# Two transformer blocks in one kernel: first norm summed in pairs, modulation rows shared out, residual spread over six memory jobs

**Profile.** One profiled execution on the slowest core, in us unless ns is written; L12 is line 12 of the kernel. 1 busy time (PEld: TensorE's weight loads), 2 busy tenths in 40 slices (PEclk: granted clock), 3 DMA queues, 4 the chain that ended last, 5 costly groups with the idle time before them and its releaser, 6 DMA issues. The chain is left out here.

```text
span 1816.1 us, 24457 instructions
## 1 busy us (share of the span) xinstructions
PE 1736.1 (96%) x9064; PEld 1423.3 (78%) x9064; DVE 848.6 (47%) x1450; ACT 689.2 (38%) x1182; POOL 340.2 (19%) x262
## 2 busy tenths in 40 slices
PE   6999999999999999998899989999999999999996
PEld 3988888778888888878887777777787788888884
DVE  4434555634445333345546565444454553535353
ACT  4225555633333222266445654322344321212121
POOL 1007565433330000034103321000200200000002
PEclk8999999999999999999999999999999999999998
DMA  7221121133333322225632101222521222222221
GB/s 302 96 91 49 56 79 40 46 119 118 115 115 119 113 92 92 92 96 217 228 116 68 64 27 44 84 91 104 208 70 47 93 93 93 93 93 92 93 93 47
DMA packets 30497, 181.32 MB, mean 100 GB/s; under 512 B 3432, under 2 KB 5864, under 8 KB 11216
## 3 DMA queue, kind: packets, MB, share of 16 engines
q1 hardware_dynamic: 22136, 150.12, 23.7%
q10 hardware_dynamic: 8280, 30.09, 4.6%
HBM read 169.57 MB, written 10.50 MB: 99 GB/s over the span
## 5 line engine op out<-in xcount | busy, mean ns | idle before, releaser
L337 PE MATMUL acc<-rarena,wh 128*128 128x512 f32 (+1 forms) x1928 | 763.3, 396 | 16.4 <-DVE farena L1738 3.6
L338 PE MATMUL acc<-rarena,wh 128*128 128x512 f32 (+1 forms) x1928 | 751.1, 390 | 0.0
L339 PE MATMUL acc<-rarena,wl 128*128 128x512 f32 (+1 forms) x1928 | 751.0, 390 | 0.0
L337 PEld LDWEIGHTS acc<-rarena,wh 128*128 128x128 f32 x1928 | 366.8, 190 | 102.3 <-issue 12.6
L339 PEld LDWEIGHTS acc<-rarena,wl 128*128 128x128 f32 x1928 | 365.0, 189 | 83.2
L338 PEld LDWEIGHTS acc<-rarena,wh 128*128 128x128 f32 x1928 | 365.6, 190 | 77.4 <-issue 0.5
L243 DVE TENSOR_TENSOR wl<-raw,wh 128x2048 fp32r<-128x2048 f32 x110 | 252.9, 2299 | 274.1 <-ACT wh L237 274.1
L237 ACT ACTIVATE wh<-raw 128x2048 fp32r<-128x2048 f32 x129 | 246.1, 1908 | 187.9 <-PE acc L339 172.6
L2045 POOL COPY farena<-farena 128x512 f32<-128x512 f32 x5 | 3.2, 637 | 827.5 <-ACT farena L1390 318.7
L371 PE MATMUL acc<-wh,rarena 128*128 128x256 f32 x384 | 110.2, 287 | 11.7 <-POOL wl L243 6.5
L243 POOL TENSOR_TENSOR wl<-raw,wh 128x2048 fp32r<-128x2048 f32 x19 | 87.0, 4577 | 157.3 <-ACT wh L237 157.3
(11 more groups left out here) (249 smaller groups left out, 1792.5 us busy)
## 6 DMA issues: line engine op xcount, KB each, us to landing
raw<-in_w SPq DMA_DIRECT2D x129, 1024.0 KB, 4.9
early<-in_wmod SPq DMA_DIRECT2D x8, 1024.0 KB, 18.8
farena<-in_gate ACTq DMA_DIRECT2D x4, 1024.0 KB, 4.9
mkv_scratch<-rarena ACTq DMA_DIRECT2D x2, 2048.0 KB, 7.4
rarena<-mkv_scratch ACTq DMA_DIRECT2D x1, 4096.0 KB, 21.0
farena<-in_rpb ACTq DMA_DIRECT2D x16, 240.0 KB, 3.7
farena<-in_x_grid SPq DMA_DIRECT2D x2, 1024.0 KB, 8.2
o_scratch<-farena ACTq DMA_DIRECT2D x8, 256.0 KB, 5.5
```

The costliest lines, as they stand in the source:

```text
L337: mm(o, w[0], m[0], start=start, stop=False)
L338: mm(o, w[0], m[1], start=False, stop=False)
L339: return mm(o, w[1], m[0], start=False, stop=stop)
```

**Starting point.**

- median of 3 runs: 1814.79 us (1812.22 to 1821.16)
- the profiled execution, its own time: 1818.26 us
- its span: 1816.1 us, mean granted TensorE clock 0.981
- TensorE matmul busy: 1736.1 us (96%)
- VectorE busy: 848.6 us (47%)
- ScalarE busy: 689.2 us (38%)
- GpSimd busy: 340.2 us (19%)

**Task.**

```python
# D_MODEL 1024, SEQ 512, context and memory 256 rows each, float32
def first_block(x, c, ctx, c_ctx, ...):
    sh, sc, gt = _modulation(c, w_mod[i], b_mod[i])
    sh_c, sc_c, gt_c = _modulation(c_ctx, w_mod[i], b_mod[i])
    h = _rmsnorm(x, pre_g[i]) * (1.0 + sc[:, None, :]) + sh[:, None, :]
    hc = _rmsnorm(ctx, pre_g[i]) * (1.0 + sc_c) + sh_c
    parts = _split_in(h @ w_in[i])                 # q, k, v, conv, gates
    kv_c = hc @ w_in[i][:, K_OFF:V_END]
    attn = _neighbourhood_attention(q, k, v, k_c, v_c, rpb[i])
    y = _mixer_out(parts, attn, ...)               # ends with @ w_o
    return x + gt[:, None, :] * _rmsnorm(y, post_g[i])

def second_block(x, mem, ...):
    x = x + _hybrid_mixer(_rmsnorm_2(x, g_mix), w_in, ...)
    x = x + _memory_cross_attention(_rmsnorm_2(x, g_mem_q), _rmsnorm_2(mem, g_mem_kv), w_q_mem, w_kv_mem, w_o_mem)
    x = x + _sq_relu_mlp(_rmsnorm_2(x, g_mlp), w1, w2)
    return _rmsnorm_2(x, g_final)
```

**Patch.** Opening: four square buffers instead of two; the token squares are added in pairs on VectorE, so four matmuls instead of eight sum them; ScalarE makes the context's modulated rows, which VectorE made; the first weight job is loaded after two slices of the modulation weights instead of four, and its high part made before the slices' evacuations; the order of work on ScalarE and VectorE is changed. WO: the memory norm's matmul stands between the two groups of its job instead of behind them. MKV: the residual's tiles are spread over jobs 1 to 6 and stand ahead of an evacuation, VectorE makes all splits (GpSimd made three), the squares alternate between two buffers, the last term of a tile comes two tiles later, and the store of `x1` one job later.

```diff
-X1_TILES = {1: (0, 1), 2: (2,), 3: (3, 4), 4: (5,), 5: (6, 7)}
-POOL_MKV = (1, 3, 5)
+X1_TILES = {1: (0,), 2: (1, 2), 3: (3,), 4: (4, 5), 5: (6,), 6: (7,)}
...
-        sq0 = [F(24, SEQ), F(26, SEQ)]
+        sq0 = [F(24, SEQ), F(26, SEQ), view(early, 72, (SEQ,)), view(early, 77, (SEQ,))]
...
# SyncE, loads of the modulation slices
-                if n == 3:
+                if n == 1:
                     load_job(0)
...
# TensorE, opening
+            for k in range(KT):
+                pe.wait_ge(s_("sq0_ready"), k + 1)
+                mm(S[1][:, 0:CTX], ones[:], sq0[k % 4][:, 0:CTX], start=k == 0, stop=k == KT - 1).then_inc(s_("acc0_done"), 1)
+            for j in range(KT // 2):
+                pe.wait_ge(s_("pair_summed"), j + 1)
+                mm(S[0][:], ones[:], sq0[2 * j % 4], start=j == 0, stop=j == KT // 2 - 1).then_inc(s_("acc0_done"), 1)
...
# TensorE, WO
             for c in range(4):
-                tiles_job(0, 2, JB["WO"] + c, 2, GB["WO"] + 2 * c, merged, k_ready=("merged_ready", 0) if c == 0 else None)
-                if c == 2:
-                    pe.wait_ge(s_("accm_done"), KT)
-                    norm_sum(S[1], rstd_m[:], CTX).then_inc(s_("summ_done"), 1)
+                tiles_job(0, 2, JB["WO"] + c, 2, GB["WO"] + 2 * c, merged, k_ready=("merged_ready", 0) if c == 0 else None,
+                          between=memory_sum if c == 2 else None)
...
# ScalarE, opening
             def ctx_hi(i):
+                act.wait_ge(s_("mods_ready"), i + 1)
+                for k in (2 * i, 2 * i + 1):
+                    f(ctx0[:, k], ctx0[:, k], ACT.Identity, scale=mod_ac[:, k:k + 1], bias=mods[:, k, 1:2]).then_inc(s_("hcf_ready"), 1)
...
-            squares(0)
-            squares(1)
+            ctx_squares()
+            token_squares(range(0, 4))
             act.wait_ge(s_("consts_ready"), 3)
             root(0)
+            token_squares(range(4, 8))
             root(1)
+            split_hi(act, 0, 2, 0)
             for n in range(8):
                 act.wait_ge(s_("mrow_done"), 4 * n + 4)
                 f(mrow[:, 256 * n:256 * n + 256], O[n % 2][:, 0:256], ACT.Copy).then_inc(s_("mrow_ready"), 1)
-                if n == 2:
+                if n == 4:
                     ctx_hi(0)
-                if n == 3:
-                    split_hi(act, 0, 2, 0)
-                if n == 4:
+                    token_hi(0)
+                if n == 5:
                     ctx_hi(1)
-                if n == 5:
-                    token_hi(0)
                 if n == 6:
                     ctx_hi(2)
-            token_hi(1)
+                    token_hi(1)
             ctx_hi(3)
...
# ScalarE, MKV
-                W(act, "acc1_done", k)
-                f(sq, x1[:], ACT.Square).then_inc(s_("sq1_ready"), 1)
+                W(act, "acc1_done", k - 1)
+                f((sq, tmp)[k % 2], x1[:], ACT.Square).then_inc(s_("sq1_ready"), 1)
...
                 split_hi(act, 0, 2, JB["MKV"] + c + 1)
-                for k in X1_TILES.get(c - 1, ()):
-                    x1_tile(k)
                 for t in range(2):
+                    for k in X1_TILES.get(c - 1, ())[t:t + 1]:
+                        x1_tile(k)
...
-                if c == 6:
+                if c == 7:
                     act.wait_ge(s_("sq1_ready"), 2 * KT)
                     act.dma_start(x_dram, y).then_inc(s_("x_spilled"), 16)
...
# VectorE, opening (order of the calls)
-            normalise(0)
+            sum_pair(0)
+            sum_pair(1)
+            rms_reciprocal(0)
+            sum_pair(2)
+            scale_ctx(0, 1)
+            sum_pair(3)
+            link(scale_ctx(2, 3, 4, 5, 6, 7))
+            rms_reciprocal(1)
+            for k in range(KT):
+                last = tt(x0[:, k], x0[:, k], S[0][:], MUL)
+            link(last)
             modulation(0)
+            token_scale(0)
             ctx_rows(0)
-            normalise(1)
             modulation(1)
+            token_rows(0)
+            token_scale(1)
             ctx_rows(1)
-            token_rows(0)
...
# VectorE, MKV
             for c in range(8):
-                if c not in POOL_MKV:
-                    v.wait_ge(s_("lo_done"), JB["MKV"] + c + 1)
-                    split_job(v, 0, 2, JB["MKV"] + c + 1)
+                v.wait_ge(s_("lo_done"), JB["MKV"] + c + 1)
+                split_job(v, 0, 2, JB["MKV"] + c + 1)
                 for t in range(2):
+                    for k in X1_TILES.get(c, ())[t:t + 1]:
+                        x1_tile(k)
...
-                for k in X1_TILES.get(c, ()):
-                    x1_tile(k)
-                if c == 6:
+                if c == 7:
                     x1_tile(KT)
+                    x1_tile(KT + 1)
```

More of the change, by code:

```diff
@@ L92, in build @@
         farena = sb("farena", [128, int(F_KB * 256)])
-        with nc.sbuf_tensor("early", [128, 77 * 256], f32) as early:
+        with nc.sbuf_tensor("early", [128, 79 * 256], f32) as early:
             pass
@@ L382, in _ @@
             pe.wait_ge(s_("consts_ready"), 3)
[L383 to L387, removed]
+            for k in range(KT):
[4 more added lines that the diff above has]
+                mm(S[0][:], ones[:], sq0[2 * j % 4], start=j == 0, stop=j == KT // 2 - 1).then_inc(s_("acc0_done"), 1)
+            pe.wait_ge(s_("silc_ready"), 4)
             for n in range(8):
@@ L398, in _ @@
                     pe.wait_ge(s_("mrow_ready"), n + 1)
-                    W(pe, "mods_read", i - 1)
+                    W(pe, "mods_ready", i - 1)
                     for m in range(4):
@@ L648, in _, with memory_sum @@
                     tiles_job(it, 4, JB["GO"] + c, 8, GB["GO"] + 2 * c, x)
+            def memory_sum():
+                pe.wait_ge(s_("accm_done"), KT)
+                norm_sum(S[1], rstd_m[:], CTX).then_inc(s_("summ_done"), 1)
             for c in range(4):
-                tiles_job(0, 2, JB["WO"] + c, 2, GB["WO"] + 2 * c, merged, k_ready=("merged_ready", 0) if c == 0 else None)
-                if c == 2:
-                    pe.wait_ge(s_("accm_done"), KT)
-                    norm_sum(S[1], rstd_m[:], CTX).then_inc(s_("summ_done"), 1)
+                tiles_job(0, 2, JB["WO"] + c, 2, GB["WO"] + 2 * c, merged, k_ready=("merged_ready", 0) if c == 0 else None,
+                          between=memory_sum if c == 2 else None)
             pe.wait_ge(s_("hm_ready"), KT)
@@ L863, in _, with ctx_squares, token_squares @@
             act.wait_ge(s_("par_in"), 16)
-            f(silc, par[:, P_C:P_C + 16], ACT.Sigmoid).then_inc(s_("sigc_ready"), 1)
-            def squares(x):
-                src, w, name, per = ((ctx0, CTX, "ctx_in", 8), (x0, SEQ, "x_in", 4))[x]
+            f(silc, par[:, P_C:P_C + 16], ACT.Sigmoid).then_inc(s_("silc_ready"), 1)
+            def ctx_squares():
+                act.wait_ge(s_("ctx_in0"), 16)
                 for k in range(KT):
-                    act.wait_ge(s_(f"{name}{k // per}"), 16)
-                    W(act, "acc0_done", KT * x + k - 1)
-                    f(sq0[k % 2][:, 0:w], src[:, k], ACT.Square).then_inc(s_("sq0_ready"), 1)
+                    W(act, "acc0_done", k - 3)
+                    f(sq0[k % 4][:, 0:CTX], ctx0[:, k], ACT.Square).then_inc(s_("sq0_ready"), 1)
+            def token_squares(tiles):
+                for k in tiles:
+                    if k % 4 == 0:
+                        act.wait_ge(s_(f"x_in{k // 4}"), 16)
+                    if k % 2 == 0:
+                        act.wait_ge(s_("acc0_done"), (6, 8, 9, 10)[k // 2])
+                    f(sq0[k % 4], x0[:, k], ACT.Square).then_inc(s_("sq0_ready"), 1)
             def root(x):
                 bank, w = ((S[1], CTX), (S[0], SEQ))[x]
-                act.wait_ge(s_("acc0_done"), KT * (x + 1))
+                act.wait_ge(s_("acc0_done"), (KT, KT + KT // 2)[x])
                 f(bank[:, 0:w], bank[:, 0:w], ACT.Sqrt, scale=1.0 / D, bias=eps).then_inc(s_("rms0_ready"), 1)
             def ctx_hi(i):
+                act.wait_ge(s_("mods_ready"), i + 1)
+                for k in (2 * i, 2 * i + 1):
+                    f(ctx0[:, k], ctx0[:, k], ACT.Identity, scale=mod_ac[:, k:k + 1], bias=mods[:, k, 1:2]).then_inc(s_("hcf_ready"), 1)
                 for k in (2 * i, 2 * i + 1):
@@ L1417, in _ @@
             v.wait_ge(s_("par_in"), 16)
-            v.wait_ge(s_("sigc_ready"), 1)
+            v.wait_ge(s_("silc_ready"), 1)
             tt(silc, silc, par[:, P_C:P_C + 16], MUL).then_inc(s_("silc_ready"), 1)
-            v.wait_ge(s_("silc_ready"), 1)
+            v.wait_ge(s_("silc_ready"), 2)
             v.wait_ge(s_("consts_ready"), 4)
@@ L1424, in _, with rms_reciprocal, sum_pair, scale_ctx @@
                 .then_inc(s_("silc_ready"), 1)
-            def normalise(x):
-                t, bank, w = ((ctx0, S[1], CTX), (x0, S[0], SEQ))[x]
+            def rms_reciprocal(x):
+                bank, w = ((S[1], CTX), (S[0], SEQ))[x]
                 v.wait_ge(s_("rms0_ready"), x + 1)
```

(42 more changed lines are left out.)

**Effect.** The kernel needs nearly the same time, 0.42% less.

The changed kernel takes 1810.22 us (median of 20 executions), the kernel before 1818.01 us (20 executions beside them): a ratio of 0.9958, 95% interval 0.9943 to 0.9974. 7.8 us were gained where 13.5 were forecast, and the time lies just outside the stated range (1796 to 1809 us).

The account below looks back on a forecast made before the run. TensorE, busy 96% of the span, was taken to set the time. Opening 5.5, memory projections 5.5 and output projection 2.5 sum to 13.5 us; 1814.8 - 13.5 = 1801.3. Predicted 1801.5 us, range 1796 to 1809.

Parts of the forecast that it names:

- the gain is the part of the holes that closes: Whole kernel: the change adds and removes no large matmul work, so only TensorE's closing holes give time; 13.5 us in sum.
- the opening: Start of the kernel: first projection 4 to 5 us earlier, and 1 us more from fewer waits in it; 5.5 in the sum.
- the output projection: WO: the memory norm's matmul one group earlier lets ScalarE free the accumulator; most of a 2.7 us wait goes, 2.5 summed.
- the memory projections: MKV: TensorE's 6.5 us of waits for GpSimd's weight splits go as VectorE makes them, tight but feasible; 5.5 to 6 us.
- The long wait before the third set of modulation columns: Opening: TensorE waits 7.5 us because ScalarE sits behind a context tile that VectorE reaches only after normalising the tokens.
- The loop of squares and matmuls: Opening: square and matmul wait for each other; four buffers and pairs drop four 512-column matmuls, some 2 us.
- The 32 matmuls: Opening: matmuls for the two norms, said to end only near 21 us, before the modulation columns.
- The first projection: Opening: starts at 45.58 us before the change; estimated to start 4 to 5 us earlier.
- The feared slower end: Residual's later store delays value-weight loads some 10 us while VectorE gives back most of 6.5 us: about 1817; slower 0.03.

**Why the prediction was right in its direction and wrong in its size.**

**Forecast 13.5 us, measured 7.8 (ratio 0.9958, 0.9943 to 0.9974).** The direction was right, from the right holes of TensorE. The time of 1810.22 us lies 1.2 us outside the range; 3.2 us of its distance from the forecast come from the base, 1814.8 us in three executions of the kernel before and 1818.0 in twenty. Faster by over 0.5% had the chance 0.77; 0.4% came, which had 0.20.

**The step that failed: "the gain is the part of the holes that closes".** The prediction added up the gains of separate stages, as if the code between them took the same time wherever it starts. It doesn't. At the end of the seventh of eight pairs of heads, the attention stage has three idle times on TensorE, 0.21, 0.22 and 0.80 us within 2.6 us, which the change doesn't touch. In the profiled execution of the changed kernel the clock went to its lower level, 1.2 GHz, inside the third of them and came back after 37.5 us, 3.8 us into the first dense projection of the next stage; that stretch cost 11.0 us (a lead of 7.96 us over the kernel before became -3.08). By their times and mean clocks, 9 of 19 executions of the changed kernel have it: 1815.7 us in the mean, the other 10 1804.8. Nine nineteenths of these 10.9 us are 5.2 us, where 5.7 are missing. **This is the main cause of the missing gain**: with 20 useless matmuls in these idle times and behind them, the changed kernel takes 1803.26 us instead of 1810.22, and none of 5 executions lies above 1805.51. The kernel before gains less by the same matmuls, 2.5 us by the medians (1816.23 us) and 4.4 by the ratio. With them in both, the two kernels stand 10 to 13 us apart instead of 7.8, so 2 to 5 of the missing 5.7 us are the clock at this place.

That the lower group stands 12.9 us below the kernel before, so near to 13.5, is in part luck: the opening and the output projection gave more than forecast in some or all executions, and the memory projections almost nothing.

**Why the change meets it more often** is open in the main. The kernels with the new opening had the long stretch in 17 of 42 executions, those with the old one in 5 of 120. Delaying only that place by 2.4 us in the kernel before, by matmuls ahead of it where TensorE has no idle time, gave it in 4 of 12. That speaks for the moment at which the idle times come, but three of 23 undelayed executions beside them had nearly as low a mean clock (0.974 to 0.975, beside 0.972 to 0.974). Delaying it by 1.2 us in the changed kernel left the share where it was (7 of 12 above 1811 us). What fixes the good and the bad moments stays open. So does which idle time counts: in two other profiled executions, that of the opening alone and that of the other two stages alone, the clock fell behind the idle times of 0.21 and 0.22 us, before the longest had begun, and stayed low for 10.2 us. The Trainium skill (TensorE: Matmul & The Clock Gate, Part 1: The HAM clock gate) says that the clock is gated by how busy the array has been recently, and that the number of matmuls at the lower clock can differ between runs of the same kernel; the two groups of executions of one kernel are of that kind. The Trainium skill also says that activity releases the throttle; here TensorE is shown busy for 10.00 of 10 us at 0.50 twice in a row, and the clock stayed low until the dense projection had run for 3.8 us. The measurement decides.

**The opening, forecast 5 to 6 us, gave 4.1 to 8.0** in six profiled executions that have it: 4.1, 4.8, 5.4, 7.8, 8.0 and 8.0, the last but one being that of the changed kernel (7.96). The long wait before the third set of modulation columns went, with 7.5 us; the longest one left is 1.8 us in the changed kernel and 3.2 in the other five. So did the projection's own waits of 2.1 us. The loop of squares and matmuls gave 0.9 us instead of 2, since TensorE now waits 1.2 and 2.4 us for VectorE's pair sums. (The 32 matmuls that the prediction counts there are 16 calls of the program, each shown twice.) The first projection started 3.7 us earlier in the changed kernel, where 4 to 5 were forecast. The rest of its 7.96 us is the 2.1 us of waits, a clock that is back at 1.00 by 50 us, and 1.7 us between 73 and 124 us, where both kernels show TensorE busy all the time at 1.00 and 91 matmuls start in 10 us instead of 88. The three executions with the small leads don't have these 1.7 us; the cause is open.

**The output projection, forecast 2.5 us, gave 4.5** (the lead over the kernel before went from -3.08 to 1.42 us), the same in all six profiled executions that have the change there. The wait of 2.7 us for the accumulator went, and with it the low clock behind it: 0.96 and 0.87 from 800 to 820 us before, 1.00 after, or 3.4 us at half clock, worth some 1.7 us by estimate. The forecast priced the wait and not the clock that follows a wait.

**The memory projections, forecast 5.5 to 6 us, gave 0.2**, and -0.5 to 1.7 in five profiled executions with the new order (this stage of the kernel before varies too: up to 2.3 us longer than in its profiled execution). This term of the sum was mis-sized. The 6.5 us of waits for GpSimd's splits (the subtractions that make the low part of a weight job) did go, and VectorE did have the time for all splits (2.29 us each). But a residual tile now stands ahead of the evacuations, and its input rows were issued 0.5 us behind a 2 MB store on ScalarE's queue. VectorE waited 3.1 us for them, TensorE 4.65 us for VectorE, and its clock then fell for 6.8 us. With only that store issued two jobs later, the stage gained 6.3 us; the kernel (with the useless matmuls) took 1800.13 us instead of 1803.26, a difference that the intervals of the two ratios don't separate. The forecast checked how busy VectorE would be, and not what each of its instructions would wait for in its new place.

**The feared slower end** came in neither form: the store of the residual one job later didn't hold back the value weights (no wait for them behind the memory projections), and VectorE gave back only a part: besides the 4.65 us for the late input rows, TensorE waits 3.9 us for its evacuations, never more than 1.7 at a time.

**What to carry to other kernels.**

When a stage is moved by a few microseconds, look at every short idle time of TensorE behind it, above all where dense projections end and small matmuls go on: here the clock fell there in some executions and not in others. List the single executions with their clocks before believing a median, and try a few useless matmuls in the idle times; here they cost 1 us at most and were worth 7 us. When work is put ahead of an evacuation, check what that work waits for, transfers on a queue included, since the accumulators now wait with it.

**What the runs showed that was not expected.**

- Three idle times of 0.21, 0.22 and 0.80 us were enough to lose 11 us: the clock fell among them and stayed low for 37.5 us of a stage that TensorE was busy in. In two other executions it fell before the third, stayed low for 10.2 us and cost 3.5 us (leads from 7.84 to 4.37, and from 1.04 to -2.43). In others the same idle times cost nothing.
- 20 more matmuls on the busiest engine made the changed kernel 7.0 us and the kernel before 2.5 us faster, by the medians.
- 5 or 10 matmuls put in as a delay moved nothing, since they fell into a wait of 2.9 us; the trace ahead of the edit would have shown it.
